# Operand addresses, decay sums, unread products and norm sums in a three-layer hybrid network

### What does this kernel compute?

```python
def rmsnorm(x, g):
    xf = x.astype(jnp.float32)
    y = xf * lax.rsqrt(jnp.mean(xf * xf, axis=-1, keepdims=True) + EPS)
    return y.astype(x.dtype) * g

def swiglu_2(x, wg, wu, wd):
    return (jax.nn.silu(x @ wg) * (x @ wu)) @ wd

def ssd_chunked(xdt, a, bm, cm):
    ...
    a_cum = jnp.cumsum(A, axis=2)
    diff = a_cum[:, :, :, None] - a_cum[:, :, None, :]
    decay = jnp.exp(jnp.where(causal, diff, -jnp.inf)).astype(dt_)
    ...

def second_block(x, p, ...):
    h = x
    for i in range(DEPTH_2):
        h = h + 0.5 * swiglu_2(rmsnorm(h, ffn1_norm[i]), ffn1_wg[i], ffn1_wu[i], ffn1_wd[i])
        h = h + hybrid_mixer_2(rmsnorm(h, mix_norm[i]), ...)
        h = h + 0.5 * swiglu_2(rmsnorm(h, ffn2_norm[i]), ffn2_wg[i], ffn2_wu[i], ffn2_wd[i])
        gate = jax.nn.sigmoid(rmsnorm(h, ple_norm[i]) @ ple_w_gate[i])
        h = h + gate * (p[i] @ ple_w_proj[i])
    return rmsnorm(h, final_norm)
```

### What was edited?

Pads move the operands of the products: those of the feed-forward layers, the memory, the mixer outputs and the gate layer from 64 bytes above the weights, modulo 512, to 64 bytes below. In the state-space scan the cumulative sums of all heads are formed once as rows (32 rows of four heads each, a rounded part and a rest with opposite sign), and each stage then picks its four heads by one fp32r product of 512 columns over 32 partitions. Products of the identity and constants, 128x256, whose result nobody reads, are queued at the norms of the post-norms, behind the last memory values, between the two products of the gate layer, and at the end. The norm sums of the feed-forward layers' inputs are queued 12 steps behind the operand in place of 8, and their spreading 4 steps later in place of 2; that of the mixer's post-norm moves as well.

```diff
--- before.py
+++ after.py
@@ -27,7 +27,9 @@
...
 NORM_PAUSE = 5
-RMS_DELAY = 8
+RMS_DELAY, RMS_ROWS = 8, 2
+RMS_DELAY_FFN, RMS_ROWS_FFN = 12, 4
+FILL_POST, FILL_MEM_Q, FILL_PLE, FILL_END = (6, 2, 6), 12, 4, 14
 RAW, SPLIT = 4, 4
@@ -331,6 +333,12 @@
...
+    def filler(self, n):
+        bank = self.small.take()
+        self.step("filler", n, bank)
+        self.small.give(bank)
     def fence(self):
@@ -377,7 +385,7 @@
...
-    def inverse_rms(self, total, width, between=0):
+    def inverse_rms(self, total, width, between=0, fill=0):
         r = Scope()
@@ -392,6 +400,8 @@
...
         else:
+            if fill:
+                self.filler(fill)
             rows()
@@ -400,7 +410,7 @@
...
-    def pre_norm(self, src, toks, gain, x):
+    def pre_norm(self, src, toks, gain, x, delay=RMS_DELAY, between=RMS_ROWS):
         s = Scope()
@@ -419,11 +429,11 @@
...
                 def finish():
-                    x.rms = self.inverse_rms(s.total, D, 2)
-                self.defer(RMS_DELAY, finish)
+                    x.rms = self.inverse_rms(s.total, D, between)
+                self.defer(delay, finish)
         return tiles
-    def add_normed(self, f, gain, factor, then):
+    def add_normed(self, f, gain, factor, then, fill=(0, 0, 0), between=0):
         s = Scope()
@@ -432,7 +442,17 @@
...
         def finish():
-            s.rms = self.inverse_rms(s.total, D)
+            if fill[0]:
+                self.filler(fill[0])
+            s.rms = self.inverse_rms(s.total, D, between, fill[1])
+            if between:
+                self.defer(between, add)
+            else:
+                add()
+        def add():
+            if fill[2]:
+                self.filler(fill[2])
             self.step("post_scale", s, 0)
@@ -452,7 +472,7 @@
...
-    def ffn(self, name, then, post_gain=None, pad=64):
+    def ffn(self, name, then, post_gain=None, pad=448):
         with ExitStack() as scope:
@@ -466,7 +486,7 @@
...
             if post_gain:
-                gather, finish = self.add_normed(f, post_gain, 0.5, then)
+                gather, finish = self.add_normed(f, post_gain, 0.5, then, FILL_POST)
                 drain(self.linear(name + "_down", hid, gather))
@@ -488,7 +508,7 @@
...
             sb = lambda n, s, st=scope: self.sb("m1_" + n, s, F32, st)
-            mem.x = Split(self, "memn", KT, scope, pad=64)
+            mem.x = Split(self, "memn", KT, scope, pad=448)
             m = self.m1 = Scope()
@@ -556,15 +576,16 @@
...
             late = scope.enter_context(ExitStack())
-            m.mixed = mixed = Split(self, "mixed", KT, late, pad=128)
+            m.mixed = mixed = Split(self, "mixed", KT, late, pad=256)
             weave(one_by_one(self.linear("mem_k", mem.x, mem.ep_k),
...
             pre = self.pre_norm(self.h, self.h_tok, "mem_pre_norm", self.xn)
-            gather, finish = self.add_normed(mem.f, "mix_post_norm", 1.0, pre)
+            gather, finish = self.add_normed(mem.f, "mix_post_norm", 1.0, pre, between=1)
             drain(self.linear("w_out", mixed, gather))
-            self.defer(4, finish)
+            self.defer(2, finish)
             drain(self.linear("mem_v1", mem.x, lambda b, acc, i: mem.ep_v(1, acc, i), tokens_out=True))
+            self.filler(FILL_MEM_Q)
@@ -673,7 +694,7 @@
...
             m.k, m.v, m.q = mem.k, mem.v, sb("q", [P, KT, T])
-            m.o = Split(self, "mem_o", KT, scope, pad=64)
+            m.o = Split(self, "mem_o", KT, scope, pad=448)
             bufs = Ring("mem_p", [sb(f"p{i}", [P, 2, 512]) for i in range(2)])
@@ -691,7 +712,7 @@
...
             self.release(self.xn.rms)
-            gather, finish = self.add_normed(mem.f, "mem_post_norm", 1.0, then)
+            gather, finish = self.add_normed(mem.f, "mem_post_norm", 1.0, then, FILL_POST)
             weave(self.linear("mem_o", m.o, gather), in_turn(head(2), head(3)))
@@ -701,6 +722,9 @@
...
         self.with_bank("ss_cum", s)
+        tmp = self.tmp.take()
+        self.with_bank("ss_rows", s, tmp)
+        self.tmp.give(tmp)
         yield
@@ -763,12 +787,14 @@
...
             s.b_rows, s.xdt = sb("b_rows", [P, 4, P]), sb("xdt", [P, 2, 2048])
+            s.pick, s.cum_rows = sb("pick", [P, 16], F32R), sb("cum_rows", [P, 512], F32R)
+            s.a_rows = sb("a_rows", [P, 4, 2, 16])
             s.xe = sb("xe", [P, 512])
...
             s.e_pair = Ring(f"e_pair{L}", [sb(f"e_pair{i}", [P, 2, P]) for i in range(2)])
-            yain = Split(self, f"m2{L}_sc_in", KT, inner, pad=64)
+            yain = Split(self, f"m2{L}_sc_in", KT, inner)
             s.yain = yain
@@ -830,7 +856,7 @@
...
             self.step("reuse", L)
-            s.yn = yn = Split(self, f"m2{L}_yn", 16, outer)
+            s.yn = yn = Split(self, f"m2{L}_yn", 16, outer, pad=384)
             s.merged = merged = Split(self, f"m2{L}_merged", KT, outer)
@@ -867,7 +893,7 @@
...
         s.p = self.sb(f"ple{L}_p", [P, 2, T], F32, scope)
-        s.px = Split(self, f"ple{L}_px", 2, scope, pad=64)
+        s.px = Split(self, f"ple{L}_px", 2, scope, pad=448)
         s.xn = Split(self, f"ple{L}_xn", KT, scope)
@@ -889,6 +915,7 @@
...
         drain(self.linear(f"ple_proj{L}", s.px, ep_proj))
+        self.filler(FILL_PLE)
         drain(self.linear(f"ple_gate{L}", s.xn, ep_gate))
@@ -948,7 +975,9 @@
...
         def pre(gain):
-            return self.pre_norm(self.h, self.h_tok, gain, self.xn)
+            ffn = gain.startswith("ffn")
+            return self.pre_norm(self.h, self.h_tok, gain, self.xn, RMS_DELAY_FFN if ffn else RMS_DELAY,
+                                 RMS_ROWS_FFN if ffn else RMS_ROWS)
@@ -975,6 +1004,7 @@
...
                 self.ple(i, s, pre("ffn1_norm_21") if i == 0 else last)
+        self.filler(FILL_END)
         r = self.inverse_rms(final[1], D)
@@ -1022,6 +1052,11 @@
...
         t.wait_ge(k.dma("consts"), "consts")
+    def filler(n, bank):
+        t.wait_free(bank, dve, act)
+        for _ in range(n):
+            mm(bank.buf[:, 0:T], ident, k.consts[:, 1:3, :].rearrange("p a t -> p (a t)"), True)
@@ -1333,6 +1368,13 @@
...
+    def ss_rows(s, tmp, bank):
+        t.wait_ge(dve, "m2_a_rows", s.L)
+        t.wait_free(bank, dve, act)
+        for n in range(4):
+            done = mm(bank.buf[0:32, P * n:P * n + P], s.a_rows[:, n, :, :].rearrange("p d q -> p (d q)"), tri, True)
+        done.then_inc(pe.inc("ss_rows", s.L), 1)
     def ss_b(s, bank):
@@ -1356,11 +1398,12 @@
...
     def ss_decay(s, st, bank):
-        t.wait_ge(dve, "m2_a", s.L)
-        t.wait_free(bank, dve, act)
-        for n in range(4):
-            done = mm(blk(bank.buf, n), wide(s.a[:, st.i, st.h0 + n:st.h0 + n + 1]), tri, True)
-        done.then_inc(pe.inc("ss_decay", s.L, st.n), 1)
+        q = 8 * st.i + st.h0 // 4
+        t.wait_ge(dve, "m2_pick", s.L)
+        t.wait_ge(dve, "ss_rows", s.L)
+        t.wait_free(bank, dve, act)
+        mm(bank.buf, s.pick[0:32, q:q + 1].to_broadcast([32, P]), s.cum_rows[0:32, :], True).then_inc(
+            pe.inc("ss_decay", s.L, st.n), 1)
...
@@ -1839,6 +1882,8 @@
...
         e.memset(s.cx[:, :, 0:2], 0.0).then_inc(dve.inc("m2_pad", s.L), 1)
+        e.tensor_tensor(s.pick[0:32, :], ident[0:32, 16:32], ident[0:32, 0:16], SUB).then_inc(
+            dve.inc("m2_pick", s.L), 1)
@@ -1884,6 +1929,10 @@
...
                                op1=MUL).then_inc(dve.inc("m2_a", s.L), 1)
+        v.wait_ge(dve)
+        every4 = s.a[:, :, :].rearrange("p i (q n) -> p n (i q)", n=4)
+        for d in range(2):
+            e.tensor_copy(s.a_rows[:, :, d, :], every4).then_inc(dve.inc("m2_a_rows", s.L), 1)
@@ -1961,6 +2010,14 @@
...
         e.tensor_copy(s.cum[:, :, :].rearrange("p i h -> p (i h)"), bank.buf[:, 0:64]).then_inc(dve.inc("ss_cum", s.L), 1)
+    def ss_rows(s, tmp, bank):
+        v.wait_ge(act, "ss_rows", s.L)
+        e.scalar_tensor_tensor(out=s.cum_rows[0:32, :], in0=bank.buf[0:32, :], scalar=k.const("later")[0:32, 15:16],
+                               in1=tmp.buf[0:32, 0:512], op0=MUL, op1=SUB).then_inc(dve.inc("ss_rows", s.L), 1)
+        dve.mark("small", bank.n)
+        dve.mark("tmp", tmp.n)
...
@@ -2371,6 +2428,11 @@
...
         act.mark("small", bank.n)
+    def ss_rows(s, tmp, bank):
+        a.wait_ge(pe, "ss_rows", s.L)
+        a.wait_free(tmp, dve, act)
+        e.copy(tmp.buf[0:32, 0:512].bitcast(F32R), bank.buf[0:32, :]).then_inc(act.inc("ss_rows", s.L), 1)
```

More of the change, by code:

```diff
@@ L1393, in tensor_program @@
     steps = {f.__name__: f for f in (
-        consts_wait, operand_read, tile, fence, rms_cols, rms_rows, m1_gates, mem_load, gp_cum, gp_v, gp_norm,
+        consts_wait, filler, operand_read, tile, fence, rms_cols, rms_rows, m1_gates, mem_load, gp_cum, gp_v, gp_norm,
         gp_scale, gp_k, gp_decay, gp_attn, gp_beta_rows, gp_L, gi_x, gi_y, gi_update, gi_u, gi_w, gs_v, gs_o,
         gs_state, gs_norm, fox_cum, fox_scores, fox_turn, fox_values, ma_scores, ma_turn, ma_values, m2_dt,
-        ss_cum, ss_b, ss_x, ss_cb, ss_decay, ss_state, ss_out, reuse)}
```

(5 more changed lines are left out.)

### Where does the old version spend its time?

The page is one execution under the profiler, slowest core; times in us unless marked ns, Lnnn a source line. Parts: engine busy times, 40 slices in busy tenths (PEclk is TensorE's granted clock), DMA queues, the critical chain, the costliest instruction groups (busy, mean ns, idle before and its releaser), DMA issues.

```text
span 2388.3 us, 42670 instructions
## 1 busy us (share of the span) xinstructions
PE 2251.9 (94%) x18686; PEld 2203.4 (92%) x18686; DVE 1547.5 (65%) x2036; ACT 1217.9 (51%) x1626; POOL 6.0 (0%) x12
## 2 busy tenths in 40 slices
PE   7998889888998999998998999999999999999997
PEld 7998889788998999998998999999999989999997
DVE  6655675466664665577767666566557776667655
ACT  5444544355444454555766444454445466645443
POOL 0000000000000000000000000000000000000000
PEclk9998899999999999999999999999999999999998
DMA  7653322243664556454444566546545543455652
GB/s 218 201 188 126 117 96 71 79 142 107 189 200 160 167 186 195 146 170 146 136 142 144 187 190 196 177 148 201 189 158 166 160 138 128 142 191 181 198 188 86
DMA packets 261674, 379.23 MB, mean 159 GB/s; under 512 B 11536, under 2 KB 146704, under 8 KB 261360
## 3 DMA queue, kind: packets, MB, share of 16 engines
q1 hardware_dynamic: 260880, 373.69, 49.1%
q0 software_dynamic: 608, 2.82, 0.4%
HBM read 375.42 MB, written 1.05 MB: 158 GB/s over the span
## 4 chain that ended last, share of the span: by engine, by line
PE 75%; DVE 15%; ACT 7%; issue 2%; DMA 1%; ACTq 0%; SPq 0%; DVEq 0%
PE acc L1017 67%; PE small L1017 8%; DVE w_lo L1431 5%; ACT w_hi L2099 2%; DVE m_x L1519 1%; ACT squares L2120 1%; DVE squares L1451 1%; ACT xn_hi L2112 1%; DVE m_conv_out L1519 1%; DMA w_raw<-w_in_dram 0%; DVE m_conv_in L1847 0%; ACT m_x L2157 0%; DVE h L1480 0%; DVE h L1488 0%; DVE tmp L1941 0%
## 5 line engine op out<-in xcount | busy, mean ns | idle before, releaser
L1431 DVE TENSOR_TENSOR w_lo<-w_raw,w_hi 128x1024 fp32r<-128x1024 f32 x708 | 853.0, 1223 | 525.6 <-ACT w_hi L2099 524.5
L1017 PE MATMUL acc<-xn_hi,w_hi 128*128 128x256 f32 x3648 | 1039.1, 285 | 52.4 <-DVE w_lo L1431 43.0
L1017 PE MATMUL acc<-xn_lo,w_hi 128*128 128x256 f32 x3648 | 1022.6, 280 | 0.0
L1017 PE MATMUL acc<-xn_hi,w_lo 128*128 128x256 f32 x3648 | 1022.2, 280 | 0.0
L2099 ACT CAST w_hi<-w_raw 128x1024 fp32r<-128x1024 f32 x708 | 724.9, 1047 | 474.0 <-PE acc L1017 455.9
L1017 PEld LDWEIGHTS acc<-xn_hi,w_hi 128*128 128x128 f32 x3648 | 699.4, 192 | 60.0 <-DVE w_lo L1431 47.8
L1017 PEld LDWEIGHTS acc<-xn_lo,w_hi 128*128 128x128 f32 x3648 | 699.1, 192 | 1.5 <-issue 1.4
L1017 PEld LDWEIGHTS acc<-xn_hi,w_lo 128*128 128x128 f32 x3648 | 697.9, 191 | 0.0
L1017 PE MATMUL acc<-g_hidden_lo,w_hi 128*128 128x256 f32 x704 | 197.1, 280 | 0.0
L1017 PE MATMUL acc<-g_hidden_hi,w_hi 128*128 128x256 f32 x704 | 196.4, 279 | 0.0
L1017 PE MATMUL acc<-g_hidden_hi,w_lo 128*128 128x256 f32 x704 | 196.4, 279 | 0.0
(11 more groups left out here) (364 smaller groups left out, 2995.6 us busy)
## 6 DMA issues: line engine op xcount, KB each, us to landing
w_raw<-w_in_dram SPq DMA_DIRECT2D x188, 512.0 KB, 3.8
w_raw<-ffn_wg_dram SPq DMA_DIRECT2D x88, 512.0 KB, 4.7
w_raw<-ffn_wu_dram SPq DMA_DIRECT2D x88, 512.0 KB, 3.8
w_raw<-ffn_wd_dram SPq DMA_DIRECT2D x88, 512.0 KB, 4.0
w_raw<-ffn_w_gate_dram SPq DMA_DIRECT2D x44, 512.0 KB, 4.9
w_raw<-ffn_w_up_dram SPq DMA_DIRECT2D x44, 512.0 KB, 4.2
w_raw<-ffn_w_down_dram SPq DMA_DIRECT2D x44, 512.0 KB, 4.0
w_raw<-m_w_out_dram SPq DMA_DIRECT2D x32, 512.0 KB, 4.5
```

What stands on the lines that cost most here:

```text
L1017: return e.matmul(out, lhs, rhs, start=start, stop=True, skip_group_check=True)
L1431: e.tensor_tensor(lo, k.raw_view(i), hi.bitcast(F32), SUB).then_inc(dve.inc("w_lo", i), 1)
```

### How fast was the old version?

| what | value |
|---|---|
| time, median of 3 runs | 2393.27 us (2390.98 to 2397.49) |
| profiled execution: its own time | 2390.12 us |
| its span | 2388.3 us |
| TensorE busy | 2251.9 us (94%) |
| VectorE busy | 1547.5 us (65%) |
| ScalarE busy | 1217.9 us (51%) |
| mean granted TensorE clock | 0.973 |
| chain that ended last | TensorE 75%, VectorE 15%, ScalarE 7% |

### What was predicted before the run?

The prediction took TensorE to bound the kernel wherever operands are ready (busy in 94% of the span); terms of 20, 16, 10 and 8 us summed to 54 us, giving 2340 us, 2.2% faster, range 2316 to 2368.

### Faster or slower?

The edit saved 1.3% of the run time.

The changed kernel took 2365.51 us (median of 4 runs, 2359.25 to 2375.23) beside 2393.67 us before (4 runs, 2390.98 to 2397.49): ratio 0.9869, 95% interval 0.9835 to 0.9903.

The account below looks back on a forecast made before the run.

Parts of the forecast that it names:

- later norm sums: Sum-of-squares waits before feed-forward layers: asking four steps later should hide about 10 us of TensorE's 28.7 us.
- step of the moved operands: Products whose operands move below the weights: 4.3 ns saved each, 23 us in all, of which 20 counted.
- decay sums: State-space scan: 256 records costing 28 us become 32 products costing 8 us; 16 us counted after new row sums, copies, subtraction.
- unread products and clock: Pauses after which the clock falls: unread products fill part of them, 8 us counted, no delay of the sums behind.
- I take the offset to be the reason: Full TensorE windows: operands 64 bytes below the weights step at 113 ns, above at 117 ns, because of the offset.
- The strongest case against: Step depends on something else, moved operands get 5 ns slower (27 us), fillers delay norm products: about 2405 us; slower 0.04.

### Why was the prediction right or wrong?

The main cause of the gain is the step of the large products, the time from the start of one to the start of the next: in two traces the time lost to steps of 118 ns in place of 113 ns fell from 31.1 to 15.1 us, 16.0 of the 30.9 us between the spans, and the new pads alone made the kernel 11.6 us faster (ratio 0.9949, 0.9922 to 0.9975). The second cause is the later norm sums, which alone gave 9.4 us (0.9959, 0.9944 to 0.9975); the intervals of the two overlap, so that the times do not settle which is larger, and the traces (16.0 us of slow steps, 14.9 us of everything else) are single ones. The direction was forecast, and so were both causes, but the rule behind the first was too strict and the sum about twice too large. That the median still fell into the stated range of 2316 to 2368 us owes something to luck: it lies 2.5 us inside, one of the four runs lies outside, and one feed-forward part that draws the other step moves the time by 7 us.

| term | forecast, us | measured, us |
|---|---|---|
| step of the moved operands | 20 | 11.6, timed alone |
| decay sums | 16 | 3.5 off the two scan stretches in the first traces (272.9 to 269.4), about 6 by the means of all traces; the row sums ahead of them cost 2.2 |
| later norm sums | 10 | 9.4, timed alone |
| unread products and clock | 8 | 1 to 4 by the traces less slow steps; the timed runs with and without them overlap |
| sum | 54 | 28.2, the whole change timed; 38.1 when timed again on another chip |

**The step that failed first: "I take the offset to be the reason", counted as 4.3 ns off every moved product.** In long streams the offset above the weights does bring the slow step: in three traces with the old pads none of the 18 down stages (three traces of six feed-forward parts) had one step below 115 ns, and a fast gate and up stage turned slow at the first down product, 12 times of 12. Only short bursts between small products ran at 113 ns at that offset. But the offset below does not force the fast step. There the stream has two steps, 113.3 and 117.8 ns, and mostly keeps the one it is in until a small product or a pause interrupts it. The kernel before, run a second time, had three of six gate and up stages slow that were all fast in the first trace. With the new pads a down stage inherits the step of the stage ahead, in 30 of 30 cases. So the pads turn a certain loss into a drawn one: a bad draw now costs gate, up and down products together, 1584 x 4.4 ns = 7 us a feed-forward part. Such draws are enough for the scatter with the pads alone, 2373 to 2401 us, but only one of those runs was traced. The single trace that the forecast rested on held six good draws of six, and looked like a rule. The count of moved products was slightly high too: beside the 3,168 that read a hidden operand, the trace has 2,016 of 256 columns in place of 2,200, since the mixed output lies 64 bytes below in both kernels.

**The step on the decay sums, "32 products of 512 columns, at about 0.26 us", mis-sized the new product.** Its sum has a slip (445 less 165 is 280 ns, not 260), which is worth under 1 us in all. The old four products did cost about 0.9 us a stage, as forecast. The new one costs 0.63 us, so 32 x (0.90 - 0.63) = 9 us should leave the two stretches of the stream into which the scans are woven; the new row sums, queued ahead of them, take 1.1 us a layer back. Between the first traces the stretches became 3.5 us shorter. Over all traces they took 272.9 to 274.9 us with the old products and 266.5 to 269.4 with the new one, 6.2 us less in the mean, so that about 4 us remain after the row sums. The excess comes from the 32 partitions: the same product over 128 partitions, with zeros in the added rows, adds 0.23 us, and the stretches then take 129.2 and 129.3 us in place of 135.3 and 134.1, together 14.4 us less than before the change. The price forecast for 512 columns was thus about right, for a product over 128 partitions. The Trainium skill, TensorE: Matmul & The Clock Gate, section The mechanism, says that a weight load is pulled ahead of matmuls in flight when its row group does not conflict with theirs or when it goes to the background weight buffer. Its list there says, more narrowly, that a load overlaps matmuls in flight only when its row group differs, and this trace does not agree: loads of all 128 rows start while the product ahead, also of 128 rows, still runs, and it is the load of 32 rows that waits. Which buffer a load takes no run here shows.

**The later norm sums were sized right.** The forecast took 10 us off the 28.7 us for which TensorE waited for the sum of squares. Alone they took that wait from 28.7 to 15.3 us, the wait for split weights stayed (49.8 to 47.8 us), and the kernel became 9.4 us faster. In the whole change the sum of squares is waited for 3.1 us only, because unread products stand in the post-norm pauses (without them it is 15.7 us); TensorE is busy there, but hardly sooner done: each of the three pauses went from 8.9 to 8.4 us.

**The clock came back, for little time.** The unread products were counted as 8 us. The mean granted clock rose from 0.973 to 0.982; with half clock as the lower level that is 129 us at 1.2 GHz before (2388.3 x 0.027 / 0.5) and 85 us after. Much of that was idle time, so the gain is small: the 12 unread products ahead of the memory's query products take 5.0 us, and the query products then take 27.4 us in place of 34.4, 2 us net. With all unread products left out the kernel took 2376.59 us in place of 2363.53, but its trace also had four slow feed-forward parts of six, where three traces with them had one or two; less the slow steps 1 to 4 us are left. Whether the unread products also change which step the next stage draws stays open.

**The strongest case against** was that the step depends on something else than the offset and the moved operands get slower. The first half was partly true. The second was not seen: a moved stage that draws the slow step runs at the 118 ns that it had before, and with unread products ahead of them the sums of squares are not waited for longer (3.1 us in all, 28.7 before).

### What carries over to other kernels?

When a stream of equal products shows two steps in one trace, take a second trace of the same program before giving the difference to what distinguishes the stages: stages that change their step between executions can't be credited in full. Judge such a kernel by the count of slow steps in the trace beside its time, since one draw here moves the time by 7 us. Before a product over few partitions replaces several over all 128, look at whether the weight loads around it still start beside the product ahead.

### What did the runs show of the hardware?

A product of 256 columns in a full stream at 2.4 GHz started every 113.3 or 117.8 ns, 272 or 283 cycles, and held either for over a thousand products. The Trainium skill, TensorE: Matmul & The Clock Gate, section Back-to-back issue gap, gives 262 cycles for 256 columns as the isolated gap between products, which counts no weight load; neither step of this stream of loads and products is that short. With the moving operand 64 bytes above the weights modulo 512 only the longer step occurred in the 18 down stages of three traces, and bursts of ten shorter steps occurred between small products; 64 bytes below, both held for whole stages. Other offsets were not tried, and what an interruption does to choose the step stays open.

A weight load of 32 partitions inside a stream of loads of 128 partitions started 0.21 us after the product ahead, and the next load 0.43 us after it; the same product with 128-partition weights added 0.23 us in all, near its 512 columns at 2.4 GHz (0.213 us).
